# First tile of a two-layer encoder step: order of the first loads, a root table ahead of time, and tap sums on GpSimd

## The chip, the cores and the metric

The kernel runs on one core of one Trainium2 chip, written against the engines directly, each with its own list of instructions and semaphores between them. The metric is the device time of one execution in microseconds, median over runs.

## The reference

One inference step of a two-layer trunk over 512 new frames and 32 frames of a running stream, with 1024 channels, all in fp32. Each layer is a mixer and then PEER, a lookup of experts:

```
p = rms_norm(x) @ w_in            # cuts: pool u, conv value, conv gate, short h, b, c
y_a = pool_mixer(u)               # causal means over 2, 4, 8, 16 frames, small matrices
z = c_val * sigmoid(c_gate)
zc = causal_depthwise(z, width 31)
y_b = silu(layer_norm(zc + b_dw, ln_g, ln_b))
y_c = s_b * causal_depthwise(s_c * s_h, width 3)
x = x + concat(y_a, y_b, y_c) @ w_out
# PEER on t = rms_norm(x): 8 heads x 16 experts of 16384 for each token
s = (t @ w_q) . sub_keys;  ids, gates = top 16 of the sums of two top 16, softmax
x = x + sum_k gates * gelu(t . expert_u[ids]) * expert_v[ids]
```

The outputs are the final norm of x and the last rows that each causal operation needs next time.

## The kernel before, in words

The 544 frames are five tiles, four of 128 frames and the 32 of the running stream, so with two layers ten items. For each item all engines run through 42 ticks of mixer and routing; the experts' rows (4 KB each) of the item before are gathered beside it. GpSimd issues these gathers, 2176 of them, one row of `rows` (a ring of 13) at a time for all partitions. VectorE makes the dot products with `expert_u` rows, TensorE sums the `expert_v` rows into `acc`.

Only the first item's mixer has nothing beside it. All engines have an order of their own for it, written by hand, and the change touches nothing else. In `before.py` that order is this.

SP (its list starts with `load_x(0)`) issues x, 16 small loads of gains and taps (`load_params`), both layers' keys, the four blocks of `w_pool`, then `w_out` and `w_q`, all on one queue, with no wait but that for the cleared `w_pool` (line 485). ScalarE issues the four quarters of `w_in` (line 761) on its own queue. After that ScalarE makes the mean square and the root for the norm (`rms_std`, lines 633 and 635), and scales x (line 642).

TensorE turns the gains (`params`), then the normed x (tick TURN_X), and projects value and gate out of `w_in` as its quarters land (`first_projection`, line 1024). Then `taps()` turns the conv taps, biases and layer-norm parameters, u is projected (line 1032), the five remaining groups (`project`, line 837), the last one (PROJ_C, line 888), and the small pool matrices (line 901).

VectorE makes the GLU once the sigmoid is there (line 1391), copies the turned taps to `chan` (`channels`, line 1161), and does 31 taps of the depthwise convolution for two of the three channel chunks (line 1189), in between the pool windows and the short convolution (`short_conv`, lines 1235 to 1250). For the third chunk ScalarE makes the 31 products `z * w` in `prod`, which lies in rows 5 to 8 of the still empty ring (`first_products`, line 749), and TensorE sums them by 31 matmuls with the identity (`first_conv`, line 1039). VectorE adds the bias while it copies the sum to `zc` (line 1401).

From there TensorE goes on with the output projection, eight chunks of `w_out` in all (`project_out`, line 828): chunk 0, the sum for the layer norm's mean (MEAN, line 908), chunk 1, the sum for the variance (VAR, line 923) and chunk 7, chunks 5 and 6, then 2, 3 and 4, which need the SiLU of the normed convolution (line 691). VectorE and ScalarE centre, square, take the root and normalise in between. x1 (line 1432) starts the second norm, whose root has a table load ahead of it in ScalarE (line 635). TensorE turns the keys meanwhile (`turn_keys`), then the normed x1, and makes queries (line 1051) and scores. VectorE picks the top 16 (from line 1263), and with the first 32 expert numbers of each token GpSimd starts to gather (line 617). Each engine works its list strictly in order.

Of the kernel before, what the change touches and what calls it, by code (L numbers as in the profile page):

```python
# [6 lines left out]
ALU = mybir.AluOpType  # L7
# [66 lines left out]
def build(nc, A, O):  # L74
# [158 lines left out]
    with ExitStack() as ctx:  # L233
        def sb(name, shape, dt=F32):
            return ctx.enter_context(nc.sbuf_tensor(name, shape, dt))
# [4 lines left out]
        def sem(name):  # L240
            return ctx.enter_context(nc.semaphore(name))
# [34 lines left out]
        hsum = sb("hsum", [P, HEADS])  # L276
        rcnt = sb("rcnt", [P, CP, TOPK])
        eps = sb("eps", [P, 1])
        x_mid = nc.dram_tensor("x_mid", [SEQ + LS, D], F32).ap()
        keys_1 = nc.dram_tensor("keys_1", [P, HEADS * NK], F32).ap()  # L280

# [32 lines left out]
        def tri(ap):  # L314
            return ap.rearrange("p (c t) -> p c t", t=P)
# [10 lines left out]
            o = 512 * half + 256 * (pair == 3) + NK * h  # L326
            return (psA, acc, psB, psB)[pair][:, o:o + NK]

        p_u0, p_c2 = tri(psH[:, 0:256]), acc[:, 512:640]

        TAPS = HC // CONV_TICKS + 1

# [12 lines left out]
        s_u0 = sem("first_u_made")  # L345
        s_pAt = sem("u_val_gate_by_token_made")
        s_pAc = sem("u_val_gate_by_token_copied")
        s_p2 = sem("first_tap_products_made")
        s_c2 = sem("first_tap_sums_made")
        s_prmT = sem("params_turned")  # L350
        s_prmS = sem("params_stored")
        s_gfin = sem("g_final_loaded")
# [99 lines left out]
        def _(sp):  # L452
# [19 lines left out]
            def load_w_out(l):  # L472
                sp.dma_start(w_out[:, :, :], A["w_out"][l].rearrange("(c p) n -> p c n", p=P)).then_inc(s_wout, 16)
# [4 lines left out]
            def load_keys():  # L478
                for l in range(DEPTH):
                    sp.dma_start(rows[:, 2 + l, :].rearrange("p (h q d) -> p h q d", h=HEADS, q=2),  # L480
                                 A["sub_keys"][l].rearrange("h q n d -> n h q d")).then_inc(s_kld, 16)

            def load_w_pool(l):
                sp.wait_ge(s_wpz, 1)
                for g in range(len(WINDOWS)):
                    r = 64 * (g % 2)
                    sp.dma_start(w_pool[r:r + 64, g // 2, r:r + 64], A["w_pool"][l, g]).then_inc(s_wp, 16)

            def load_x(m):
                if m:  # L490
                    sp.wait_ge(s_xst, 16 * m)
                    sp.wait_ge(s_xn2, m)
                    if turned(m - 1, 1):
                        sp.wait_ge(s_qtT, turned(m - 1, 1))
                if layer(m):
                    sp.wait_ge(s_xost, stored(above(m)))
                for q in range(loads(m)):
                    n = width(m)
                    sp.dma_start(xb[q * n:(q + 1) * n, :], x_source(m)).then_inc(s_x, 16)
# [73 lines left out]
                    sp.dma_start(xb[:, :], A["g_final"].rearrange("(a d) -> a d", a=1).partition_broadcast(P))\  # L573
                        .then_inc(s_gfin, 16)

            load_x(0)
            load_params()
            load_keys()
            load_w_pool(0)
            load_w_out(0)  # L580
            load_w_q(0)
            for tick in range(TICKS):
                mixer(0, tick)
            for n in range(ITEMS + 2):
# [7 lines left out]

        @block.gpsimd
        def _(pool):
            nc.gpsimd.memset(w_pool[:, :, :], 0.0).then_inc(s_wpz, 1)
            nc.gpsimd.memset(ident[:, :], 0.0).then_inc(s_const, 1)
            nc.gpsimd.iota(iota_i[:, :], pattern=[[1, TOPK]], base=0, channel_multiplier=0).then_inc(s_const, 1)
            pool.wait_ge(s_const, 2)
            nc.gpsimd.affine_select(out=ident[:, :], in_=ident[:, :], compare_op=ALU.not_equal, fill=1.0,
                                    base=0, pattern=[[-1, P]], channel_multiplier=1).then_inc(s_const, 1)  # L600
            for at, (kind, m, i) in enumerate(FETCHES):
                j = at % RING
                if kind == "u":
                    if i % SPICK == 0:
                        pool.wait_ge(s_ids, routed(m, i // SPICK))
                    table, index = eu, ids[:, i:i + 1]
                else:
                    if i == 0:
                        pool.wait_ge(s_idsT, m + 1)
                    a, b = place(m, i)  # L610
                    t = per_band(m) * a + b
                    table, index = ev, idsT[:, m % 2, t:t + 1]
                if at == RING - 1:
                    pool.wait_ge(s_sc2, 1)
                if at >= RING:
                    pool.wait_ge(s_free[j], at // RING)
                nc.gpsimd.indirect_dma_start(out=rows[:, j, :], out_offset=None, in_=table[:, :],  # L617
                                             in_offset=bass.IndirectOffsetOnAxis(ap=index, axis=0))\
                    .then_inc(s_row[j], 16)

        @block.scalar
        def _(act):
# [122 lines left out]
            def first_products():  # L745
                act.wait_ge(s_z, 1)
                act.wait_ge(s_prmS, 1)
                for k in range(HC + 1):
                    step(nc.scalar.activation(prod[:, k, :], zbuf[:, CC - 1, k:k + P], ACT.Copy,
                                              scale=chan[:, 0, CC - 1, k:k + 1]))  # L750
                settle()
                act.sem_inc(s_p2, 1)

            def first_queries():
                for pair in range(HEADS // 2):
                    act.wait_ge(s_qry, pair + 1)
                    nc.scalar.copy(qT0[:, 2 * pair:2 * pair + 2, :], q0[pair])\
                        .then_inc(s_qT, 1)

            for j in range(4):  # L760
                act.dma_start(w_in[:, 2 * j:2 * j + 2, :],
                              A["w_in"][0, 2 * j * P:(2 * j + 2) * P, :].rearrange("(c p) n -> p c n", p=P))\
                    .then_inc(s_win[j], 16)
            act.wait_ge(s_ones, 1)
            for tick in range(SCORES):
                mixer(0, tick)
                if tick == GATE_SIGMOID:
                    first_products()
                if tick == NORM2:
                    keep_keys()  # L770
            first_queries()
# [15 lines left out]
        def _(pe):  # L787
# [231 lines left out]
            def first_projection():  # L1019
                pe.wait_ge(s_hT, 1)  # L1020
                for k in range(DC8):
                    pe.wait_ge(s_win[k // 2], 16)
                    for c in range(CP, DC8):
                        last = nc.tensor.matmul(psB[:, c * P:(c + 1) * P], w_in[:, k, c * P:(c + 1) * P], hT[:, k, :],
                                                start=k == 0 and c in (CP, 4), stop=k == DC8 - 1,
                                                skip_group_check=True)
                last.then_inc(s_pA, 1)
                taps()
                pe.wait_ge(s_gnS, 1)
                for k in range(DC8):  # L1030
                    for c in range(CP):
                        last = nc.tensor.matmul(p_u0[:, c, :], w_in[:, k, c * P:(c + 1) * P], hT[:, k, :],
                                                start=k == 0 and c == 0, stop=k == DC8 - 1, skip_group_check=True)
                last.then_inc(s_u0, 1)

            def first_conv():
                pe.wait_ge(s_p2, 1)
                for k in range(HC + 1):
                    last = nc.tensor.matmul(p_c2, ident[:, :], prod[:, k, :], start=k == 0, stop=k == HC)
                last.then_inc(s_c2, 1)  # L1040

            def first_queries():
                pe.wait_ge(s_hT2, 1)
# [30 lines left out]
                scores(3).then_inc(s_sc2, 1)  # L1076

            params()
            pe.wait_ge(s_ones, 1)
            for _ in mixer(0, TURN_X):  # L1080
                pass
# [3 lines left out]
                    pass  # L1085
            for _ in mixer(0, POOL_MIX):
                pass
            first_conv()
            pe.wait_ge(s_yc, 1)
            pe.wait_ge(s_yp, 1)  # L1090
            project_out(0, 0, True, False)
            for _ in mixer(0, MEAN):
                pass
            project_out(0, 1, False, False)
            for tick in (VAR, OUT_B, OUT_C):
                for _ in mixer(0, tick):
                    pass
            turn_keys()
# [22 lines left out]
        def _(dve):  # L1121
            steps = [0]

            def step(ins):
                ins.then_inc(dve_step, 1)
                steps[0] += 1
# [236 lines left out]
            def mixer(m, tick):  # L1363
# [32 lines left out]
                if CONV <= tick < CONV + CONV_TICKS:  # L1396
                    yield from taps(m, taps_of(tick))
                    if tick == CONV + CONV_TICKS - 1:
                        if m == 0:
                            dve.wait_ge(s_c2, 1)  # L1400
                            step(nc.vector.tensor_scalar(zc[:, CC - 1, :], p_c2, chan[:, l, CC - 1, BIAS:BIAS + 1], None,
                                                         ALU.add))
                        settle()
                        dve.sem_inc(s_zc, 1)
                if tick == SHORT:
# [76 lines left out]
                    pass  # L1482
            for _ in histories(0):
                pass
            for _ in mixer(0, GLU):
                pass
            channels()
            for tick in (CONV, HISTORY, CONV + 1, CONV + 2, SHORT, CONV + 3):
                for _ in mixer(0, tick):
                    pass  # L1490
# [53 lines left out]
```

## Time and profile before

| | us |
|---|---|
| median of 3 runs | 3112.31 |
| lowest, highest | 3111.12, 3113.97 |
| profiled execution | 3113.23 |
| its span, first to last instruction | 3111.2 |
| TensorE busy | 2183.4 (70%) |
| VectorE busy | 2169.3 (70%) |
| GpSimd busy | 2046.4 (66%) |
| moved by DMA | 1201.35 MB, 386 GB/s |

The profile is that of one execution. In its rows PE is TensorE's matmul and PEld its weight load, DVE is VectorE, ACT ScalarE, POOL GpSimd and SP SyncE; a q behind an engine is its sequencer, where DMAs are issued. An fp32 matmul shows as two matmul instructions. L12 is line 12 of the kernel. Times are from the span's start. In brackets stands how long the engine had been idle, and what ended that.

### The profile page before, as it was taken

The numbers are of one execution on the slowest core, as the hardware profiler recorded it, in microseconds if no ns is written. First come the engines' busy times: TensorE is split into PE (matmuls) and PEld (weight loads), VectorE is DVE, ScalarE is ACT, GpSimd is POOL, SyncE is SP. The second block draws the span as 40 slices with busy tenths as digits, with TensorE's granted clock in tenths as the row PEclk, the third lists the DMA queues.
The fourth block names the chain that finished last, engine by engine and source line by source line (L and its number), as shares of the span: only waits on it lengthen the run. The fifth ranks groups of instructions, "written<-read, shape, count | busy, mean of one in ns | idle before, by whom it ended". The sixth has DMA issues, their size and how long they took to land.

```text
span 3111.2 us, 23586 instructions
## 1 busy us (share of the span) xinstructions
PE 2183.4 (70%) x7198; PEld 754.9 (24%) x7198; DVE 2169.3 (70%) x5644; ACT 268.8 (9%) x515; POOL 2046.4 (66%) x2184
## 2 busy tenths in 40 slices
PE   7231797558877975488976477848997737675599
PEld 6211222222322221122322122312332212110122
DVE  4899478996777886727279997883718999646500
ACT  2110110100000000010100100001011010000000
POOL 0357467767776775566767677777676767767675
PEclk9665898879998987699988688969998868887799
DMA  6589899999999999999999999999999999999998
GB/s 246 199 315 409 313 370 409 410 410 409 392 409 407 401 410 411 394 404 387 409 375 390 392 401 408 409 405 408 385 410 366 406 392 409 410 401 410 401 410 344
DMA packets 331689, 1201.35 MB, mean 386 GB/s; under 512 B 40994, under 2 KB 41386, under 8 KB 329514
## 3 DMA queue, kind: packets, MB, share of 16 engines
q0 software_dynamic: 313344, 1140.99, 93.1%
q1 hardware_dynamic: 17130, 49.94, 4.2%
q10 hardware_dynamic: 1088, 8.91, 0.7%
q8 instruction: 57, 0.93, 0.1%
q14 instruction: 70, 0.57, 0.0%
HBM read 1188.82 MB, written 10.87 MB: 386 GB/s over the span
## 4 chain that ended last, share of the span: by engine, by line
PE 29%; DVE 23%; DMA 21%; POOL 18%; issue 8%; ACT 1%; ACTq 0%; DVEq 0%; POOLq 0%
PE acc L1013 19%; POOL rows L617 18%; DMA rows<-in_expert_v,idsT 17%; DVE rows L1461 9%; DMA rows<-in_expert_u,ids 3%; PE psA L828 2%; PE psB L956 2%; DVE psB L1189 2%; PE psA L881 2%; DVE work L1276 1%; DVE work L1269 1%; DVE work L1266 1%; PE psB L864 1%; DVE work L1310 1%; DMA w_in_sb<-in_w_in 1%
## 5 line engine op out<-in xcount | busy, mean ns | idle before, releaser
L1013 PE MATMUL acc<-rows,strip 128*32 128x512 f32 x4352 | 1408.4, 636 | 427.4 <-DMA rows<-in_expert_v,idsT 401.6
L1461 DVE CUSTOM_DVE_ANT_0 rows<-rows,psH 128x1024 f32<-128x1024 f32 x1088 | 1289.6, 1219 | 290.9 <-DMA rows<-in_expert_u,ids 268.4
L617 POOL DMA_INDIRECT rows<-in_expert_u,ids x1088 | 1020.2, 938 | 566.8 <-issue 299.8
L617 POOL DMA_INDIRECT rows<-in_expert_v,idsT x1088 | 1025.1, 942 | 475.0 <-issue 301.3
L1013 PEld LDWEIGHTS acc<-rows,strip 128*32 128x32 f32 x4352 | 336.1, 113 | 1404.5 <-issue 732.5
L828 PE MATMUL psA<-w_out_sb,hT 128*128 128x512 f32 x320 | 166.4, 667 | 55.5 <-ACTq L694 40.1
L1189 DVE SCALAR_TENSOR_TENSOR psB<-zbuf,chan,psB 128x128 f32<-128x128 f32 (+1 forms) x841 | 201.8, 330 | 1.7 <-DVE work L1212 1.2
L1468 DVE TENSOR_TENSOR x_out<-acc,x_out 128x1024 f32<-128x1024 f32 x10 | 12.2, 1222 | 238.3 <-PE acc L1013 237.9
L864 PE MATMUL psB<-w_in_sb,hT 128*128 128x512 f32 x288 | 143.5, 649 | 48.5 <-DVE hT L1170 48.5
L956 PE MATMUL psB<-w_q_sb,hT 128*128 128x512 f32 x288 | 140.2, 636 | 32.3 <-DVE hT L1170 32.3
L881 PE MATMUL psA<-w_in_sb,hT 128*128 128x512 f32 x288 | 131.9, 605 | 0.0
L828 PEld LDWEIGHTS psA<-w_out_sb,hT 128*128 128x128 f32 x320 | 64.5, 213 | 153.2 <-issue 93.7
L1263 DVE MAX8 work<-psB 128x8 f32<-128x128 f32 x72 | 16.1, 286 | 122.2 <-PE psA L982 107.6
L735 ACT COPY strip<-coefT 128x8 f32<-128x8 f32 x136 | 27.2, 205 | 811.9 <-PE acc L1013 811.2
L864 PEld LDWEIGHTS psB<-w_in_sb,hT 128*128 128x128 f32 x288 | 57.3, 208 | 139.1 <-issue 89.8
L1461 DVE DVE_READ_ACCUMULATOR2_ANT dots<- 128x1 f32 x1088 | 89.9, 83 | 0.0
L956 PEld LDWEIGHTS psB<-w_q_sb,hT 128*128 128x128 f32 x288 | 55.8, 202 | 119.7 <-issue 81.0
L789 PE MATMUL psB<-ident,hT 128*128 128x128 f32 x80 | 16.6, 374 | 94.5 <-ACT hT L642 94.5
L881 PEld LDWEIGHTS psA<-w_in_sb,hT 128*128 128x128 f32 x288 | 53.2, 193 | 74.8 <-issue 74.8
L1432 DVE TENSOR_TENSOR x_mix<-psA,x_mix 128x1024 f32<-128x1024 f32 x10 | 12.2, 1224 | 58.7 <-PE psA L828 58.5
L888 PE MATMUL psB<-hT,w_in_sb 128*128 128x128 f32 (+1 forms) x160 | 21.2, 290 | 44.4 <-DVEq L1392 44.4
L789 PE MATMUL psA<-ident,gates 128*128 128x128 f32 x1 | 0.5, 474 | 70.7 <-DVEq L1330 70.7
(185 smaller groups left out, 1341.7 us busy)
## 6 DMA issues: line engine op xcount, KB each, us to landing
rows<-in_expert_u,ids POOLq DMA_INDIRECT x1088, 11.3
rows<-in_expert_v,idsT POOLq DMA_INDIRECT x1088, 10.5
w_in_sb<-in_w_in ACTq DMA_DIRECT2D x4, 2176.0 KB, 18.0
w_in_sb<-in_w_in SPq DMA_DIRECT2D x4, 2176.0 KB, 23.4
w_out_sb<-in_w_out SPq DMA_DIRECT2D x2, 4096.0 KB, 18.7
w_q_sb<-in_w_q SPq DMA_DIRECT2D x2, 4096.0 KB, 24.7
x_out<-x_mid SPq DMA_DIRECT2D x10, 512.0 KB
x_mid<-x_mix SPq DMA_DIRECT2D x8, 512.0 KB, 6.6
```

The source lines that it names most:

```text
L617: nc.gpsimd.indirect_dma_start(out=rows[:, j, :], out_offset=None, in_=table[:, :], in_offset=bass.IndirectOffsetOnAxis(ap=index, axis=0))\
L828: last = nc.tensor.matmul(psA[:, half:half + 512], yT[:, c, :], w_out[:, c, half:half + 512], start=start, stop=stop)
L864: last = nc.tensor.matmul(psB[:, half:half + 512], hT[:, k, :], w_in[:, k, half:half + 512], start=k == 0, stop=k == DC8 - 1, skip_group_c ...
L881: nc.tensor.matmul(psA[:, half:half + 512], hT[:, k, :], w_in[:, k, D + half:D + half + 512], start=k == 0, stop=k == DC8 - 1, skip_group_ ...
L956: last = nc.tensor.matmul(psB[:, half:half + 512], hT[:, k, :], w_q[:, k, half:half + 512], start=k == 0, stop=k == DC8 - 1, skip_group_ch ...
L1013: last = nc.tensor.matmul(acc[LS * a:LS * (a + 1), half:half + 512], strip[:, first:first + LS], rows[:, at % RING, half:half + 512], star ...
L1189: step(nc.vector.scalar_tensor_tensor(out=to[:, c, 0:L], in0=z, scalar=w, in1=p_conv[:, c, 0:L], op0=ALU.mult, op1=ALU.add))
L1266: step(nc.vector.max_index(out_i[:, 0:8], out_v[:, 0:8], values))
L1269: step(nc.vector.match_replace(r, out_v[:, 0:8], values, LOWEST))
L1276: step(nc.vector.max_index(out_i[:, 8:16], out_v[:, 8:16], r))
L1310: step(nc.vector.tensor_tensor(onehot[half], abf[:, half, :, :].unsqueeze(3).to_broadcast([P, 2, TOPK, TOPK]), iota_f[:, 0:TOPK].unsqueeze ...
L1461: nc.vector.tensor_tensor_reduce(rows[:, j, :], rows[:, j, :], psH[:, :], 1.0, 0.0, ALU.mult, ALU.add, dots[:, r:r + 1]).then_inc(s_free[j ...
```

## The change

It has four parts, all in the order for the first item.

1. x is the first load on ScalarE's queue, ahead of the four quarters of `w_in`. SP issues gains, taps and `w_pool`, then waits until the last quarter of `w_in` has landed, and issues `w_out`, `w_q` and the keys after it.
2. TensorE turns the taps right behind the gains, ahead of x, and VectorE copies them to `chan` ahead of the GLU.
3. ScalarE makes a root of one column (`root_table`) before the first norm and again behind the first item's SiLU, so that its table is loaded there.
4. The 31 products of the third chunk are summed by GpSimd instead of TensorE: five adds that each fold the upper half of the slices onto the lower, with a wait for the add before. The bias goes into ScalarE's first product. TensorE's chunks 1, 5 and 6 of the output projection move ahead of the mean, which now waits for GpSimd's sum.

```diff
@@ SP
-            load_x(0)
             load_params()
-            load_keys()
             load_w_pool(0)
+            sp.wait_ge(s_win[3], 16)
             load_w_out(0)
             load_w_q(0)
+            load_keys()
@@ GpSimd
+            def first_conv():
+                pool.wait_ge(s_p2, 1)
+                left = HC + 1
+                while left > 2:
+                    half = (left + 1) // 2
+                    nc.gpsimd.tensor_tensor(prod[:, 0:left - half, :], prod[:, 0:left - half, :],
+                                            prod[:, half:left, :], ALU.add).then_inc(s_p2, 1)
+                    left = half
+                    pool.wait_ge(s_p2, 1 + len([h for h in (16, 8, 4, 2) if h >= left]))
+                nc.gpsimd.tensor_tensor(zc[:, CC - 1, :], prod[:, 0, :], prod[:, 1, :], ALU.add).then_inc(s_c2, 1)
...
+            first_conv()
             for at, (kind, m, i) in enumerate(FETCHES):
@@ ScalarE
-                for k in range(HC + 1):
+                step(nc.scalar.activation(prod[:, 0, :], zbuf[:, CC - 1, 0:P], ACT.Identity,
+                                          bias=chan[:, 0, CC - 1, BIAS:BIAS + 1], scale=chan[:, 0, CC - 1, 0:1]))
+                for k in range(1, HC + 1):
...
+            def root_table():
+                nc.scalar.activation(junk[:, :], eps[:, :], ACT.Sqrt)
...
+            act.dma_start(xb[:, :], x_source(0)).then_inc(s_x, 16)
             for j in range(4):
...
             act.wait_ge(s_ones, 1)
+            root_table()
             for tick in range(SCORES):
                 mixer(0, tick)
...
+                if tick == SILU:
+                    root_table()
@@ TensorE
             params()
+            taps()
             pe.wait_ge(s_ones, 1)
...
-            first_conv()
             pe.wait_ge(s_yc, 1)
             pe.wait_ge(s_yp, 1)
             project_out(0, 0, True, False)
-            for _ in mixer(0, MEAN):
+            project_out(0, 1, False, False)
+            for _ in mixer(0, OUT_B):
                 pass
-            project_out(0, 1, False, False)
-            for tick in (VAR, OUT_B, OUT_C):
+            pe.wait_ge(s_c2, 1)
+            for tick in (MEAN, VAR, OUT_C):
@@ VectorE
-                        if m == 0:
-                            dve.wait_ge(s_c2, 1)
-                            step(nc.vector.tensor_scalar(zc[:, CC - 1, :], p_c2, chan[:, l, CC - 1, BIAS:BIAS + 1], None,
-                                                         ALU.add))
...
+            channels()
             for _ in mixer(0, GLU):
                 pass
-            channels()
```

The `taps()` inside `first_projection` goes, and so do TensorE's `first_conv` and the name `p_c2`.

## Rows read from the trace of the kernel before

**Rows 1.** One row of the page's 40 slices: busy tenths of the DMA engines

```profile
DMA  6589899999999999999999999999999999999998
```

**Rows 2.** Timeline, first gather (start, us, engine line op tiles)

```profile
106.66 1.09 POOL L617 DMA_INDIRECT rows<-in_expert_u,ids  x1 [104.83 <-DVEq L1333]
```

**Rows 3.** The chain that ended last, 0 to 54 us (start us, us, what)

```profile
2.28 26.40 DMA w_in_sb<-in_w_in
28.73 4.44 PE psB L1024 x24
33.17 0.49 PE acc L789 x6
...
51.73 1.79 PE psB L888 x16
```

**Rows 4.** Timeline, 53 to 77 us

```profile
53.80 7.09 PE L1039 MATMUL acc<-rows,ident 128*128 128x128 f32 x62
...
57.64 0.56 DVE L1250 TENSOR_TENSOR hT<-psA,hT 128x384 f32<-128x384 f32 x1
...
62.51 0.91 PE L908 MATMUL psB<-work,ones 128*128 128x128 f32 x6
...
65.64 9.61 PE L828 MATMUL psA<-w_out_sb,hT 128*128 128x512 f32 x22
...
67.86 1.26 ACT L691 ACTIVATE hT<-work,chan 128x128 f32<-128x128 f32 x3 [0.31 <-DVE work L1415]
...
76.15 1.23 DVE L1432 TENSOR_TENSOR x_mix<-psA,x_mix 128x1024 f32<-128x1024 f32 x1 [8.32 <-PE psA L828]
```

**Rows 5.** Timeline, 10 to 26 us

```profile
10.60 0.33 SPq L464 DMA_DIRECT2D rows<-in_w_sc  x1
...
12.13 1.94 PE L789 MATMUL psA<-ident,hT 128*128 128x128 f32 x8 [1.83 <-ACT hT L642]
...
15.39 6.97 PE L1024 MATMUL psB<-hT,w_in_sb 128*128 128x128 f32 x48 [1.32 <-DVE hT L1170]
...
22.75 2.95 PE L1024 MATMUL psB<-hT,w_in_sb 128*128 128x128 f32 x24 [0.39 <-DMA w_in_sb<-in_w_in]
```

**Rows 6.** DMA queues, 12:13 and 26:28 us (packets, MB, share)

```profile
q1 hardware_dynamic: 3, 0.00, 1.2%
...
q10 hardware_dynamic: 10, 0.04, 5.4%
```

**Rows 7.** Two stretches (busy by engine, granted clock, DMA share, GB/s)

```profile
28.00:30.00 2.00, 1.27 (x6) 1.27 (x7) 0.00 (x0) 0.00 (x0) 0.00 (x0) 0.62 0.06 22
...
84.00:86.00 2.00, 2.00 (x9) 2.00 (x10) 0.00 (x0) 0.00 (x0) 0.00 (x0) 0.50 0.80 326
```

**Rows 8.** Timeline, ScalarE's tap products, and GpSimd's operations of the start

```profile
0.99 0.20 POOL L596 MEMSET ident<- 128x128 f32 x1
...
1.24 0.13 POOL L597 IOTA iota_i<- 128x16 int32 x1
...
1.54 0.29 POOL L599 TENSOR_SCALAR_AFFINE_SELECT ident<-ident 128x128 f32<-128x128 f32 x1 [0.17 <-POOL iota_i L597]
...
34.99 9.17 ACT L749 ACTIVATE rows<-zbuf,chan 128x128 f32<-128x128 f32 x31 [1.29 <-DVE chan L1161]
```

**Rows 9.** Timeline, 78 to 91 us

```profile
78.57 1.28 ACT L635 ACT_TABLE_LOAD   x1
...
81.59 1.09 PE L789 MATMUL psB<-ident,hT 128*128 128x128 f32 x8 [3.74 <-ACT hT L642]
...
84.00 6.65 PE L1051 MATMUL psB<-hT,w_q_sb 128*128 128x128 f32 x32 [1.32 <-DVE hT L1170]
```

**Rows 10.** Timeline of ScalarE, two roots of the end

```profile
2771.10 1.05 ACT L633 ACTIVATE work<-x_out 128x1024 f32<-128x1024 f32 x1
...
2772.28 0.29 ACT L635 ACTIVATE stat<-stat,eps 128x1 f32<-128x1 f32 x1
```

**Rows 11.** DMA issues until 120 us (KB each, us to landing)

```profile
w_out_sb<-in_w_out SPq DMA_DIRECT2D x1, 4096.0 KB, 13.2
```

More of the change, by code:

```diff
@@ L278, in build @@
         eps = sb("eps", [P, 1])
+        junk = sb("junk", [P, 1])
         x_mid = nc.dram_tensor("x_mid", [SEQ + LS, D], F32).ap()
@@ L327, in scores0 @@
             return (psA, acc, psB, psB)[pair][:, o:o + NK]
-        p_u0, p_c2 = tri(psH[:, 0:256]), acc[:, 512:640]
+        p_u0 = tri(psH[:, 0:256])
         TAPS = HC // CONV_TICKS + 1
@@ L347, in build @@
         s_pAc = sem("u_val_gate_by_token_copied")
-        s_p2 = sem("first_tap_products_made")
-        s_c2 = sem("first_tap_sums_made")
+        s_p2 = sem("first_tap_products_made_and_halved")
+        s_c2 = sem("first_tile_last_conv_done")
         s_prmT = sem("params_turned")
@@ L1027, in first_projection @@
                 last.then_inc(s_pA, 1)
-                taps()
                 pe.wait_ge(s_gnS, 1)
@@ L1034, in first_projection @@
                 last.then_inc(s_u0, 1)
[L1036 to L1040, printed above, removed]
             def first_queries():
```

## The prediction

> **What bounds the kernel now.** I first read the slices of the page. From the third slice of 40 on the 16 DMA engines are busy for 80% and more of each [rows 1]: the expert gathers fill the run. Every edit lies before the first gather, which starts at 106.66 us, held until then by VectorE's expert numbers [rows 2]. Nothing after it is changed, and everything after it is timed from it, so a microsecond won or lost ahead of it is one of the total. The question is only when that gather starts.
>
> Ahead of it I followed the chain of waits. It runs through the last quarter of w_in (26.40 us until it has landed, at 28.69), 24 projection matmuls (4.44), the six tap transposes (0.49), TensorE without a gap to the third projection's end (51.73 + 1.79 = 53.52) [rows 3], the first convolution's sums on TensorE until 60.89, and the output projection, whose last sum lets VectorE make x1 at 76.15 (call that E) [rows 4]. Then come the second norm, the queries and the top-16 work.
>
> **x first, and w_in alone.** Before, x is the first load on SP's queue. TensorE turns the normed x at 12.13, starts projecting at 15.39 and is level with w_in at 22.75 [rows 5]. The change puts `taps()` ahead of that turn. It waits for ten small loads, of which SP issues the last at 10.60 [rows 5]. SP's queue q1 serves only 3 packets in the whole microsecond from 12 us [rows 6], beside w_in's: the one-row loads crawl. The keys' packets behind them show from 15 us, so I put the taps' landing before at about 15. Without x's 0.5 MB ahead of them on their queue (its bytes fill q1 until about 5) it comes about 3 us sooner: 12.3, with ends 10.6 and 15. The turn starts after the six tap transposes, at 13.1; from its 12.13 to the projection's 15.39 is 3.26, so the projection starts at 16.4, a microsecond later than now. An earlier x and root table are thus hidden by this wait.
>
> The last w_in packets are those of a tail: 10 packets in 26 to 28 us [rows 6], while q1 moves keys. Keys move behind w_q, and w_out cannot start before w_in. With no keys the bulk, over at about 25.9, could end a little sooner and the tail be shorter; I take 26.7 for the last landing (2.0 sooner), ends 25.9 and 28.1. TensorE needs 6.97 for the first half and 2.95 for the third quarter [rows 5]; before, it then idled from 25.69 to 28.73, 3.04. From 16.4 the three quarters give 26.3, and an idle of 0.4. The fourth quarter took 4.44 because the granted clock stood at 0.62 and lower after that idle [rows 7]; it now takes 2.95. First projection's end: 29.65 instead of 33.17, 3.5 gained; ends 28.9 and 32.0 (taps landing at 15).
>
> The tap transposes leave, 0.49, so all that TensorE does up to the third projection moves by 4.0: its end comes at 49.5. VectorE is not in the way: its taps start 3.9 sooner too, with the copy of the channel parameters ahead of the GLU.
>
> **The tap sums.** 62 matmul instructions (7.09) leave TensorE [rows 4]. The same 31 slices become five GpSimd adds over 15, 8, 4, 2 and 1 slices, 30 x 128 = 3840 columns. The trace has no two-input operation on GpSimd. Bounds: its select over 128x128 took 0.29 [rows 8], 2.3 ns a column with its fixed part, so 30 such pieces 8.7 us; the memset of the same size took 0.20 [rows 8], 6.0 us as lower end; the iota took 0.13 for 16 columns [rows 8], 8.1 ns a column, 31 us as upper end, far off because nearly all of it is fixed. The select is nearest in kind and size: 8.7 and some gaps, 10. ScalarE's products start with the GLU: now 34.99 [rows 8], then 31.0, ready at 40.3. GpSimd is done at 50, and the mean needs it only at about 63. Slack 13 us, cost nothing; upper end where it decides, below. The bias moves into ScalarE's first product, free beside this slack, and VectorE's bias add at the end of the taps goes.
>
> **What is late next.** TensorE now waits for the short convolution: its last VectorE op ended at 57.64 + 0.56 = 58.20 [rows 4], 4.7 after the third projection, hence now at 54.2. The output projection starts at 54.3 instead of 60.9. But four of its eight chunks (16 instructions) now stand ahead of the mean. At 9.61/22 = 0.43 each [rows 4] that is 6.9. And TensorE has idled 4.3 us (50.0 to 54.3) before them. In both places of this phase where it paused over 3 us the granted clock then was the low level, 1.2 GHz: 0.62 in 28 to 30 and 0.50 in 84 to 86 [rows 7]. What that cost: 4.44 - 2.95 = 1.5 once; the 32 query matmuls took 6.65 [rows 9] against 32/24 x 2.95 = 3.9 warm, 2.7 more. I add their middle, 2.1, with 0 and 3.4 as ends. The mean then starts at 54.3 + 6.9 + 2.1 = 63.3, where before it started at 62.51 [rows 4]: all that was gained so far is spent, and 0.8 besides.
>
> From the mean to SiLU's end it took 67.86 + 1.26 - 62.51 = 6.6 [rows 4], a chain of short steps on three engines, which stays: 69.9. Before, 76.15 - 69.12 = 7.0 of projection was still behind it. Now three chunks are, 12 instructions, 5.2, and 0.1 to start: E = 75.2 instead of 76.15. **Gain 0.9**, ends -2.7 (taps late by 2.3, low clock at 3.4) and 3.7 (w_in 0.7 better, clock kept).
>
> **The root table.** The load before the second norm's root, 1.28 us at 78.57 [rows 9], goes: it is made ahead, behind SiLU, while TensorE projects. Square stands between; the last tile shows a Square and a root 1.2 us apart with no load between them [rows 10], so Square doesn't throw the root's table out. **Gain 1.28**, straight on the path. At the start the same edit is hidden by the taps.
>
> **The queries.** TensorE idles 3.7 us there before the turn and 1.3 again before the queries [rows 9]. The first gap shrinks by 1.28. If the clock falls as now, the low stretch may be shorter or longer; middle of the two prices again 2.1 for 2.7: **gain 0.6**. If it holds, gain 2.7.
>
> **w_out, w_q, keys.** w_out took 13.2 from issue to landing [rows 11]. Issued behind w_in at 26.9 it lands by 40, w_q by about 53, keys by about 60 at the same rate; they are wanted at 54, 82 and 75. Behind SP's new wait on its queue stand these three and then the store of x1, far later. Cost nothing; cover 14 us for w_out. w_pool's four small loads come before the wait, wanted at 49.
>
> **Sum.** 0.9 + 1.28 + 0.6 = 2.8 us. The profiled execution took 3113.23 (span 3111.2 and 2.03 around it): 3110.4. The three runs' median lies 0.9 under it; from 3112.31 the sum gives **3109.5**.
>
> **Rivals.**
> 1. The clock holds before the queries, as the shorter gap could allow: gain 0.9 + 1.28 + 2.7 = 4.9, 3107.4. For it: idle of 2.4 and 1.3 with 1.1 of transposes between; against it: it fell with 3.7 and 1.3.
> 2. TensorE keeps the full clock into the output projection too: 2.1 more, 3107.4 alone, 3105.3 with the first. Against it: both pauses of 3 us lost it.
> 3. The taps land as late as before, at 15: the first projection ends 2.3 later and so does E: gain 0.5, 3111.8. For it: their queue crawled for as long as w_in moved.
>  A small form of the same is that GpSimd's last adds hold VectorE in the short convolution (49.6 to 54.2): adds of 128 to 256 columns, 0.3 to 0.6 us each by the select's rate, so 1 us at most: 3110.5.
>  A rule speaks for that form. The Trainium skill, SBUF — State Buffer, "Who interferes with whom", says that a VectorE instruction with two SBUF inputs and a GpSimd one that reads SBUF lock each other out for the whole instruction. The short convolution's tap operations are of that kind. The trace before has no GpSimd operation beside it, so it neither shows nor excludes this.
>  The Trainium skill, GPSIMD Engine Reference, "3.1 Elementwise", gives about 2.6 cycles at 1.2 GHz for each element of a two-input add; an estimate by it is 8.3 us for the 3840 columns, and the sum would be the same.
> 4. Slower: GpSimd's sum ends the wait for the mean. Place: TensorE's wait on it before the mean. From 40.3 to 63.3 are 23 us; it decides from 6.0 ns a column (the select's rate is 2.3) and eats the whole gain from 6.7. At the iota's rate the sum takes 31 us, and the mean starts 8 later: 3112.3 - 2.8 + 8 = 3117.5. For it: GpSimd has never run this operation here, and the rows bound it from far only. Against it: a factor of nearly three is missing.
>
> **How the numbers follow.** Forecast 46%, first rival 25%, second 10%, third 14%, of it 2% for its small form, fourth 5%. The runs of before lie within 1.7 us either way. 8 in 10: from 3104.0 (second with first, a low run, and the better w_in in part) to 3113.0 (third with a high run). What a measurement can tell is about 0.2%, 6.2 us, so faster than that needs 3106.1 or less: most of the second rival and a little of the first, 15%. Slower than 3118.5 needs rival 4 at its worst or something unseen: 4%. The rest is the same, 81%.
>
> **What would show it.** The first gather at about 103.9. Last w_in quarter landed at 26.7; turn of x after 12, held by the taps' loads; projection's end near 29.7 with the clock at 1.00. No tap sums on TensorE; a pause of about 4 us before the output projection and a low clock in it; the mean near 63.3, not sooner; E at 75.2. No table load between Square and root at 77. GpSimd done near 50. Wrong would be: a mean that waits for GpSimd, a gather before 100 or after 106.7, or a total that doesn't follow the first gather.

## The result: 15 us slower, from a wait in front of the first projection

The changed kernel takes 3127.34 us (median of 8 runs, 3125.97 to 3129.91), the kernel before 3112.45 beside it (8 runs). The ratio is 1.0049, its 95% interval 1.0038 to 1.0060. Forecast were 3109.5 in a range of 3104.0 to 3113.0. The profiled execution took 3127.97, its span 3126.0.

From the timeline of the changed kernel, in the columns of [rows 2]; between these rows others are left out:

```profile
5.03 1.01 ACT L647 ACTIVATE psA<-x_mix 128x1024 f32<-128x1024 f32 x1
...
31.02 0.85 PE L812 MATMUL acc<-ident,rows 37*128 37x37 f32 x6 [22.70 <-DMA rows<-in_w_sc]
31.80 1.97 PE L812 MATMUL psA<-ident,hT 128*128 128x128 f32 x8
35.08 13.45 PE L1047 MATMUL psB<-hT,w_in_sb 128*128 128x128 f32 x96 [1.32 <-DVE hT L1185]
...
59.20 8.84 POOL L602 TENSOR_TENSOR rows<-rows 128x1920 f32<-128x1920 f32 x4 [57.36 <-ACTq L768]
66.24 1.95 PE L911 MATMUL psB<-hT,w_in_sb 128*128 128x128 f32 x16
68.11 0.45 POOL L606 TENSOR_TENSOR work<-rows 128x128 f32<-128x128 f32 x1
72.99 9.52 PE L851 MATMUL psA<-w_out_sb,hT 128*128 128x512 f32 x16 [4.36 <-DVEq L1271]
82.35 0.83 PE L931 MATMUL psB<-work,ones 128*128 128x128 f32 x6
...
94.44 1.23 DVE L1443 TENSOR_TENSOR x_mix<-psA,x_mix 128x1024 f32<-128x1024 f32 x1 [6.85 <-PE psA L851]
96.88 0.29 ACT L649 ACTIVATE stat<-stat,eps 128x1 f32<-128x1 f32 x1
98.61 1.97 PE L812 MATMUL psB<-ident,hT 128*128 128x128 f32 x8 [2.46 <-ACT hT L656]
101.89 5.37 PE L1065 MATMUL psB<-hT,w_q_sb 128*128 128x128 f32 x32 [1.32 <-DVE hT L1185]
123.28 1.10 POOL L631 DMA_INDIRECT rows<-in_expert_u,ids  x1 [54.71 <-DVEq L1348]
```

The second row holds the cause. x is normed early (its Square begins at 5.03), but TensorE stands for 22.70 us in front of the tap transposes, "until DMA rows<-in_w_sc". The turn of x, at 12.13 in [rows 5], comes at 31.80. By then all of w_in has landed, and 96 instructions have still to run: they take 13.45 and end at 48.53, where before the last 24 ended at 33.17, 15.4 earlier. From there on nothing is far from forecast: x1 comes 45.9 us behind that end instead of 43.0 (76.15 - 33.17 before [rows 4]), 2.9 lost, and the first gather 28.8 behind x1 instead of 30.5, 1.7 won. The first gather comes at 123.28 against 106.66 [rows 2], 16.6 later, and the profiled execution is 14.7 longer. Two microseconds are given back somewhere in the gathers behind; runs of one kernel differ by as much as 4 to 5, and I did not follow it up.

What SP's queue (q1) does in the changed kernel shows in its DMA queues from 22 to 24 us and from 26 to 28 us (packets, MB, share of 16 engines), and in the row of 26 to 28 us, in the columns of [rows 7]:

```profile
q10 hardware_dynamic: 97, 0.84, 100.0%
q1 hardware_dynamic: 6, 0.01, 1.0%
...
DMA packets 13, 0.05 MB, mean 26 GB/s; under 512 B 3, under 2 KB 8, under 8 KB 8
...
q10 hardware_dynamic: 8, 0.04, 5.3%
q1 hardware_dynamic: 5, 0.01, 1.0%
```

```profile
26.00:28.00 2.00, 0.00 (x0) 0.00 (x0) 0.00 (x0) 0.00 (x0) 0.00 (x0) 1.00 0.06 26
```

With w_in at full rate q1 gets 6 packets in 2 us; with nearly all of w_in gone it still gets 5 in 2 us, and the 16 engines together are busy for 0.06: as much as one of sixteen. Of the 13 packets in those 2 us five are over 8 KB, w_in's, and five between 512 B and 2 KB, the size of a row of `w_dw` (384 fp32, 1.5 KB). So one engine is working off a backlog in which a small packet and one of w_in's alternate, some 0.4 us for a pair, and it ends both w_in and the taps. The two loads of `w_dw` have 62 rows; at 0.4 us each that is an estimated 25 us, and they were issued at 3.06 and 4.76.

### The profile page after: what moved, and what is told of

Its sections match the earlier page's. It is cut to its first block, busy times and chain, and to the rows that moved or that the text cites. A ratio compares the mean times of both kernels' runs of the same rounds, so it can differ in the third digit from the quotient of the medians.

```text
span 3126.0 us, 23466 instructions
## 1 busy us (share of the span) xinstructions
PE 2185.6 (70%) x7136; PEld 751.0 (24%) x7136; DVE 2169.0 (69%) x5643; ACT 268.0 (9%) x516; POOL 2055.2 (66%) x2189
## 4 chain that ended last, share of the span: by engine, by line
PE 29%; DVE 21%; POOL 20%; DMA 20%; issue 8%; ACT 1%; SPq 0%; DVEq 0%; ACTq 0%; POOLq 0%
POOL rows L631 20%; PE acc L1036 18%; DMA rows<-in_expert_v,idsT 17%; DVE rows L1472 9%; DMA rows<-in_expert_u,ids 3%; PE psA L851 2%; PE psB L979 2%; DVE psB L1204 2%; PE psB L887 2%; PE psA L904 1%; DVE work L1291 1%; DVE work L1284 1%; DVE work L1281 1%; DMA rows<-in_w_sc 1%; DVE work L1325 1%
## 5 line engine op out<-in xcount | busy, mean ns | idle before, releaser
L1278 DVE MAX8 work<-psB 128x8 f32<-128x128 f32 x72 | 16.1, 286 | 122.8 <-PE psA L1005 108.1
```

## Experiments

Medians in us. "Beside before" is the difference from the median of the kernel before, run beside each; the ratio is not the quotient of the two medians (for e8 that would be 0.9992). "Gather" is the start of the first gather in the profiled execution (106.66 before).

| run | edit | gather | total | beside before | ratio, 95% |
|---|---|---|---|---|---|
| changed kernel | all four parts | 123.28 | 3127.34 | +14.9 | 1.0049 (1.0038-1.0060) |
| e1_taps_back | without part 2 | 108.29 | 3113.38 | +1.5 | 1.0006 (0.9996-1.0015) |
| e2_taps_first | before + part 2 | 119.92 | 3125.73 | +13.8 | 1.0045 (1.0028-1.0062) |
| e3_split_taps | changed, w_dw as 16 + 15 rows | 109.34 | 3114.92 | +3.0 | 1.0009 (0.9999-1.0018) |
| e10_thirty_one | changed, w_dw as 30 + 1 rows | 110.92 | 3114.47 | +2.1 | 1.0006 (0.9996-1.0015) |
| e9_hold_w_in | changed, w_in behind the taps | 114.90 | 3119.56 | +7.2 | 1.0026 (1.0015-1.0036) |
| e4_split_before | before, w_dw as 16 + 15 rows | 104.15 | 3110.09 | -1.8 | 0.9996 (0.9987-1.0006) |
| e5_sum_alone | before + part 4 | 110.36 | 3115.19 | +3.3 | 1.0011 (1.0002-1.0020) |
| e6_root_alone | before + part 3 | 104.28 | 3109.91 | -2.0 | 0.9993 (0.9984-1.0002) |
| e7_mended_gpsimd | changed, mended, early mean | 103.85 | 3109.33 | -2.6 | 0.9991 (0.9982-1.0000) |
| e8_mended_tensor | before + parts 1, 3, split | 102.31 | 3109.42 | -2.5 | 0.9988 (0.9979-0.9997) |
| e11_warm | e7 + matmuls in the pause | 105.66 | 3109.79 | -2.6 | 0.9991 (0.9982-1.0000) |
| e12_root_split | before + part 3, split | 102.84 | 3109.00 | -3.4 | 0.9991 (0.9982-1.0000) |

### Which part costs the 15 us

e1_taps_back takes the second part out of the changed kernel, e2_taps_first puts it alone into the kernel before:

```diff
             params()
-            taps()
             pe.wait_ge(s_ones, 1)
@@ first_projection
                 last.then_inc(s_pA, 1)
+                taps()
                 pe.wait_ge(s_gnS, 1)
@@ VectorE
-            channels()
             for _ in mixer(0, GLU):
                 pass
+            channels()
```

> The changed kernel with its second part undone: TensorE turns the taps behind the first projection again, and VectorE copies them behind the GLU. Theory (the taps' loads are late, and x waits behind them): x is turned at about 10 us, the projection starts near 13.5, the last quarter of w_in still lands near 29.3 (the changed kernel's 29.3, with the keys already gone from beside it), the first projection ends near 33.7, and the first gather comes 14 to 15 us before the changed kernel's 123.28, near 109; total near 3114. Rival (x or the taps' position does not matter, GpSimd's sum and the new order of the output projection cost the 15 us): the first gather stays near 123, total near 3127.

> The kernel before with the second part alone: taps turned ahead of x. Theory: the ten loads of taps end only with w_in, near 30 us or later (x stands ahead of them on SP's queue here, the keys behind), so the first projection starts near 34 to 36 and runs its 96 instructions in 13.4: end 47 to 49 instead of 33.17, total 3126 to 3128. Rival (the taps are late in the changed kernel only through w_pool's loads or the missing x on the queue): they land near 15, the projection starts at 19, total near 3113.

Timeline of e1_taps_back, then of e2_taps_first:

```profile
10.47 1.94 PE L812 MATMUL psA<-ident,hT 128*128 128x128 f32 x8 [1.83 <-ACT hT L656]
...
29.25 4.31 PE L1047 MATMUL psB<-hT,w_in_sb 128*128 128x128 f32 x24 [3.35 <-DMA w_in_sb<-in_w_in]
```

```profile
30.89 0.85 PE L789 MATMUL acc<-ident,rows 37*128 37x37 f32 x6 [20.22 <-DMA rows<-in_w_sc]
```

Both went as the theory has it. Without the second part the total falls from 14.9 us above before to 1.5, at 1.0006 (0.9996 to 1.0015); with nothing but it the kernel before rises to 1.0045 (1.0028 to 1.0062). x on another queue and the keys out of the way do not matter: the taps land at 30.89 here and at 31.02 in the changed kernel. e1 also shows that w_in's tail is not the keys': with the keys behind w_q its last quarter still lands at 29.25, 28.1 us after w_in's first issue, against 28.69 before [rows 3], 27.9 after it.

### Why the taps are late

The 31 rows of w_dw are one transfer, and so are each bias and gain of the layer norm. e3_split_taps cuts w_dw in two, for both layers:

```diff
-                    sp.dma_start(taps[TAP:TAP + HC + 1, :], A["w_dw"][l]).then_inc(s_prm, 16)
+                    sp.dma_start(taps[TAP:TAP + 16, :], A["w_dw"][l, 0:16, :]).then_inc(s_prm, 16)
+                    sp.dma_start(taps[TAP + 16:TAP + HC + 1, :], A["w_dw"][l, 16:HC + 1, :]).then_inc(s_prm, 16)
@@
-                pe.wait_ge(s_prm, 16 * 5 * DEPTH)
+                pe.wait_ge(s_prm, 16 * 6 * DEPTH)
```

e10_thirty_one cuts at 30 instead of 16. e9_hold_w_in leaves the loads and holds w_in:

```diff
             act.dma_start(xb[:, :], x_source(0)).then_inc(s_x, 16)
+            act.wait_ge(s_prm, 16 * 5 * DEPTH)
             for j in range(4):
```

> The changed kernel with each layer's 31 rows of w_dw loaded as 16 rows and 15 rows instead of one transfer of 31. Theory (31 rows have no common divisor with the 16 DMA engines, so one engine carries all 62 packets and takes turns with w_in's 8.7 KB packets, about 0.37 us for each turn): the packets spread, the taps land near 13 to 17 instead of 31.0, the last quarter of w_in near 26.3 instead of 29.3, the first projection ends 30 to 34 instead of 48.5; total 3110 to 3114. Rival (small loads are late for any shape while w_in moves, or because SP issues them late): the taps land near 30 again and the total stays at 3127.

> The changed kernel with w_dw's 31 rows loaded as 30 rows and 1 row. Theory (a transfer is dealt to as many of 16 engines as divide its rows: 15 for 30 rows, one for 31): the 30 rows spread two to an engine, the taps land a turn or two for each layer later than with 16 and 15, at 17 to 19, total 3115 to 3116. Rival (any transfer of more than 16 rows that 16 does not divide goes through one engine): they land near 31 as in the changed kernel, total 3127.

> The changed kernel with ScalarE's four w_in loads held until the ten loads of taps have landed. Theory (the 62 packets of w_dw are slow only because each waits for one of w_in's 8.7 KB packets on their one engine): with nothing beside them they land by 9 to 12 us instead of 31.0; w_in then needs its 24 us and ends near 35, the first projection near 38, total 3116 to 3119. Rival (the one-engine transfer is slow by itself, or SP is late): they land past 20 us, total above 3127.

The tap transposes in e3_split_taps, e10_thirty_one and e9_hold_w_in, and in the last one the final quarter of w_in:

```profile
17.30 0.85 PE L813 MATMUL acc<-ident,rows 37*128 37x37 f32 x6 [7.98 <-DMA rows<-in_w_sc]
```

```profile
18.16 0.85 PE L813 MATMUL acc<-ident,rows 37*128 37x37 f32 x6 [8.84 <-DMA rows<-in_w_sc]
```

```profile
10.24 0.85 PE L813 MATMUL acc<-ident,rows 37*128 37x37 f32 x6 [4.72 <-DMA rows<-in_w_sc]
...
10.22 2.04 ACTq L782 DMA_DIRECT2D w_in_sb<-in_w_in  x4
...
35.44 4.53 PE L1048 MATMUL psB<-hT,w_in_sb 128*128 128x128 f32 x24 [3.79 <-DMA w_in_sb<-in_w_in]
```

Two more transfers, with the same bytes, move the landing from 31.0 to 17.3, so it is neither SP's issue nor small loads as such. 30 rows and 1 do nearly as well as 16 and 15, so it is not the length either. It is the number 31. The Trainium skill gives the rule, in DMA: Bandwidth & Descriptors, "Why a DMA increments its semaphore by 16 and not by 1": a transfer is spread over the largest number of engines up to 16 that divides its outer dimension, and over one if nothing does. The three runs agree (31.0, 17.3, 18.2), and so does the share of 0.06 above. Without w_in beside them the same 31-row loads land at 10.2, so each packet is quick by itself: the 21 us are turns behind w_in's packets. The totals were less well met: e3 came out at 3114.9 (3110 to 3114 expected; its taps landed 0.3 outside the range and the last quarter of w_in at 27.5 instead of 26.3), e9 at 3119.6 (3116 to 3119 expected; TensorE stood for 3.79 us before the last quarter and then took 4.53 for it).

e9 gives w_in's own time too: 25.2 us from its first issue to the last landing with almost nothing beside it, against 28.1 in the changed kernel (1.16 to 29.3, when SP goes on behind its wait for w_in) and 27.9 before (0.74 to 28.69). In e3 and e10, where nothing but the shape of `w_dw` differs from the changed kernel, SP goes on at 27.47 and 27.62 instead of 29.34: the engine with the taps' packets ends w_in 1.7 to 1.9 us late. The rest of the difference from e9 is not split further; x's 0.5 MB and the other small loads moved beside w_in there. e4_split_before makes the cut of e3 alone in the kernel before.

> The kernel before with the same split of w_dw's rows and nothing else. Theory (the one engine that carries the 62 packets is also the one that ends w_in late): the last quarter of w_in lands near 26.3 instead of 28.69 though the keys still move beside it, TensorE idles under 1 us before it and keeps the clock, first projection ends near 29.5 instead of 33.17, first gather near 103, total 3108.5. Rival (the keys stretch w_in's tail): nothing moves, 3112.4.

```profile
27.96 2.94 PE L1025 MATMUL psB<-hT,w_in_sb 128*128 128x128 f32 x24 [1.01 <-DMA w_in_sb<-in_w_in]
```

The landing came only 0.7 sooner than 28.69, a third of what the theory gave it. The keys still move beside w_in here, which may be why; e12 and e8, without and with the new load order, have it at 27.76 and 27.42. But TensorE idled 1.01 instead of 3.04 and kept its clock (2.94 for the quarter instead of 4.44), and the gather came 2.5 earlier. The ratio, 0.9996 (0.9987 to 1.0006), does not prove the gain by itself.

### What the other parts are worth

e5_sum_alone is the diff of part 4 on the kernel before, e6_root_alone that of part 3.

> The kernel before with the fourth part alone: GpSimd sums the products, TensorE's chunks 0, 1, 5 and 6 stand ahead of the mean. Theory (the new order costs more than the 7 us of tap sums give): first projection's end stays at 33.2 and the third at 53.5, the output projection starts at 58.3 instead of 60.9 but at the low clock, the mean near 67, x1 at 78.5 to 79.7 instead of 76.15; first gather near 109, total 3114 to 3115.5. Rival (the 7 us taken off TensorE are a gain of some size, as the 2.5 us earlier start suggests): x1 at 74, total 3110.

> The kernel before with the third part alone, both roots of one column. Theory (the second table load is on the path, the first hidden): no load between Square and root at 77; the normed x1 comes 1.28 earlier, first gather at 105.4, or up to 2 earlier still if TensorE keeps its clock over the shorter pause; total 3110 to 3111. Rival (hidden behind TensorE or the keys' copies): first gather at 106.7, total 3112.

Timeline of e5_sum_alone:

```profile
57.10 9.98 PE L843 MATMUL psA<-w_out_sb,hT 128*128 128x512 f32 x16 [4.34 <-DVEq L1263]
66.92 0.83 PE L923 MATMUL psB<-work,ones 128*128 128x128 f32 x6
...
79.01 1.23 DVE L1435 TENSOR_TENSOR x_mix<-psA,x_mix 128x1024 f32<-128x1024 f32 x1 [6.85 <-PE psA L843]
```

Timeline of e6_root_alone:

```profile
78.45 0.19 ACT L634 ACTIVATION_READ_ACCUMULATOR psA<-x_mix 128x1 f32 x1
78.67 0.29 ACT L636 ACTIVATE stat<-stat,eps 128x1 f32<-128x1 f32 x1
...
82.81 5.47 PE L1058 MATMUL psB<-hT,w_q_sb 128*128 128x128 f32 x32 [1.32 <-DVE hT L1177]
```

Part 4 costs 3.3 us (1.0011, 1.0002 to 1.0020). The 16 instructions ahead of the mean take 9.98 behind a pause of 4.34 us, 3.1 more than the 6.9 they need at 2.4 GHz, and x1 stands at 79.01 though the first projection ended 1.2 sooner here than before (at 31.96): 47.1 us behind it instead of 43.0. Part 3 brings 2.4 of gather: 1.28 of load, and 1.2 because the queries take 5.47 instead of 6.65. In the total it shows as 2.0, which its interval (0.9984 to 1.0002) does not prove.

e7_mended_gpsimd is the changed kernel with the split, with the taps behind the projection, and with the mean back in its old place:

```diff
             project_out(0, 0, True, False)
-            project_out(0, 1, False, False)
-            for _ in mixer(0, OUT_B):
-                pass
             pe.wait_ge(s_c2, 1)
-            for tick in (MEAN, VAR, OUT_C):
+            for _ in mixer(0, MEAN):
+                pass
+            project_out(0, 1, False, False)
+            for tick in (VAR, OUT_B, OUT_C):
```

e8_mended_tensor is the kernel before with parts 1 and 3 and the split, TensorE still summing. e12_root_split leaves part 1 out of that as well. e11_warm is e7 with this ahead of the wait for the short convolution:

```diff
+            pe.wait_ge(s_wout, 16)
+            for half in (0, 512, 0, 512):
+                nc.tensor.matmul(psH[:, half:half + 512], ident[:, :], w_out[:, 0, half:half + 512], start=True, stop=True)
             pe.wait_ge(s_yc, 1)
```

> The changed kernel with w_dw split into 16 and 15 rows, the taps turned behind the first projection again, and the mean back behind chunk 0 of the output projection (GpSimd still sums, loads and roots as changed). Theory: last quarter of w_in at 27.2, first projection's end 30.2, output projection from 55.4 at the low clock at first, the mean at about 59.3, no wait for the SiLU, x1 at 73.0, first gather near 102, total 3107.5. Rival (the early mean waits for VectorE's last taps or for GpSimd and the gain is lost): x1 at 76 or later, total 3111 or more.

> The kernel before with the first part (load order), the third (root table) and the split of w_dw, TensorE still summing the products. Theory: as in the run beside it until the third projection; the tap sums cover the pause in which TensorE would lose its clock, so they cost only 2.5 us less that loss: x1 at 73.2, first gather near 102.5, total 3107.9, within 1 us of the version with GpSimd's sum. Rival (taking the sums off TensorE is what gains): 3 us or more above that version.

> The kernel before with the root table ahead and w_dw split, and x, the keys and w_out in their old places. Theory (the two gains add, the new load order is worth under 1 us once w_dw no longer ends w_in): first gather near 102.5, total 3108.3. Rival (the load order carries part of the gain of the two mended versions): first gather 104 or later, total 3110.

> The version with GpSimd's sum, split w_dw, taps behind the projection and the early mean, with eight matmul instructions (128x512, result unused, into psH) in the pause before the output projection; they add work and change no output. Theory (the pause costs the clock, 1.5 to 2.6 us of slow projection): granted clock 1.00 from 52 to 60 us, from the pause's end to x1 16.0 instead of 17.8, x1 41.2 us behind the first projection's end instead of 43.0, total 3107.5. Rival (that phase is bound by VectorE's last taps and the norm's chain, not the clock): x1 stays 43.0 behind, total 3109.3.

Timeline of e7_mended_gpsimd:

```profile
27.56 4.57 PE L1048 MATMUL psB<-hT,w_in_sb 128*128 128x128 f32 x24 [2.39 <-DMA w_in_sb<-in_w_in]
...
57.27 3.78 PE L852 MATMUL psA<-w_out_sb,hT 128*128 128x512 f32 x4 [4.35 <-DVEq L1272]
61.21 1.16 PE L932 MATMUL psB<-work,ones 128*128 128x128 f32 x6 [0.16 <-DVEq L1416]
...
75.10 1.23 DVE L1444 TENSOR_TENSOR x_mix<-psA,x_mix 128x1024 f32<-128x1024 f32 x1 [8.32 <-PE psA L852]
```

Timeline of e8_mended_tensor:

```profile
27.42 2.94 PE L1033 MATMUL psB<-hT,w_in_sb 128*128 128x128 f32 x24 [2.06 <-DMA w_in_sb<-in_w_in]
...
73.34 1.23 DVE L1441 TENSOR_TENSOR x_mix<-psA,x_mix 128x1024 f32<-128x1024 f32 x1 [8.32 <-PE psA L837]
```

Timeline of e11_warm, and its row for 62 to 64 us in the columns of [rows 7]:

```profile
52.63 3.60 PE L1106 MATMUL psH<-w_out_sb,ident 128*128 128x512 f32 x8
57.14 1.98 PE L852 MATMUL psA<-w_out_sb,hT 128*128 128x512 f32 x4 [0.91 <-DVEq L1275]
61.08 1.11 PE L932 MATMUL psB<-work,ones 128*128 128x128 f32 x6 [1.96 <-DVEq L1419]
61.98 3.42 PE L852 MATMUL psA<-w_out_sb,hT 128*128 128x512 f32 x4
```

```profile
62.00:64.00 2.00, 2.00 (x4) 0.97 (x4) 0.56 (x1) 1.16 (x2) 0.00 (x0) 0.50 0.00 0
```

e7, e8 and e12 come out at 3109.3, 3109.4 and 3109.0. In the profiles of e7 and e8 x1 is 43.0 us behind the first projection's end (75.10 - 32.13 and 73.34 - 30.36). e12 has the same 43.0, and so has the kernel before. So with the old place of the mean it makes no difference who sums the products: TensorE's 7 us fill the pause that it would otherwise wait out. The new load order is worth nothing measurable either: e12 does without it, and its gather comes 0.5 later than in e8. e7 missed its gather by 2 us, mostly because TensorE lost its clock ahead of the last quarter (4.57 instead of 2.94), which e8 kept after a pause only 0.3 shorter.

e11 missed. The filling held the clock for the first chunk (1.98 instead of 3.78), but the mean then waited 1.96 us for VectorE's last taps, the clock fell after that, and chunk 1 took 3.42. x1 came 44.4 behind the projection, later than in e7, and the total did not move. The rival had the cause, though not the 43.0: the start of the mean is set by VectorE. It comes 29.1 us behind the first projection's end in e7 and in e11 alike, 29.3 in e8. So in e7 the low clock behind the pause cost nothing, and keeping it in e11 only moved the low stretch behind the mean, where it cost 1.4.

The best versions come out below both kernels: e12 at 0.9991 (0.9982 to 1.0000) of before and e8 at 0.9988 (0.9979 to 0.9997), e12 with a split transfer and two one-column roots as its only edits; its interval touches 1, and only e8's excludes it.

## Why the prediction was wrong, by its steps

| step | forecast | changed kernel |
|---|---|---|
| taps landed | 12.3, ends 10.6 and 15 | 31.0 |
| w_in's last quarter landed | 26.7, ends 25.9 and 28.1 | 29.3 |
| first projection's end | 29.65 | 48.53 |
| from there to the third's end | 19.9 | 19.7 |
| to the output projection | 4.8 | 4.8 |
| four chunks, to the mean | 9.0 | 9.36 |
| mean to x1 | 11.9 | 12.1 |
| x1 to the first gather | 28.6 | 28.8 |
| GpSimd's sum | 10 | 9.4 |

**The step that failed** is the landing of the taps, in "x first, and w_in alone". Its third rival had the mechanism, a turn of x that waits for the tap loads, but gave it 2.3 us at most, because I held the 15 us for an upper end. Measured are 31.0. That number came from the first packets of the keys, which stand behind the taps on the queue. They did not mark the taps' end: the keys are spread over many engines (from 26 to 28 us of the kernel before q1 moves 1038 packets, 0.27 MB, at 72.8% of 16 engines) and overtook the taps' packets, which sat on one. Nor was it the one-row loads that crawled, as the prediction reads its 3 packets, but the two of 31 rows. The forecast without that step stands: its gain of 2.8, less the 18.9 us by which the first projection's end was missed, puts the gather 16.1 later; it came 16.6 later. The prediction's 13.1 for the turn is 0.3 more than its 12.3 and 0.49 give; the measured step is 0.78 (31.02 to 31.80), so nothing hangs on it.

The trace of before had the answer. Nothing there waited for the taps' loads. The only row that bounds their landing from above is the transposes' own, which ran at 33.17 [rows 3], so the honest upper end was 33. And the kernel before shows the backlog itself, from 28 to 29 us, when w_in's last packet has come; the prediction argued from 12 and 26 us alone [rows 6]:

```profile
DMA packets 15, 0.02 MB, mean 22 GB/s; under 512 B 1, under 2 KB 15, under 8 KB 15
## 3 DMA queue, kind: packets, MB, share of 16 engines
q1 hardware_dynamic: 14, 0.02, 5.7%
```

The reader is to see 14 packets of 512 B to 2 KB in that microsecond. The keys' are about 260 B by the count above; the rows of the ten loads that `taps()` waits for are 1.5 KB. So these loads are still on their way at 28 us, at 5.7% of 16 engines: about one engine again. The last taps' issue at 10.60 [rows 5] says nothing of that.

**The keys as the cause of w_in's tail** were wrong too (e1). The 2.0 us that their removal was to give did not come; w_in landed at 29.3 instead of 26.7, and what moves it is the split of `w_dw`, by 1.7 to 1.9 in the changed kernel (e3, e10) and by 0.7 in the kernel before (e4). In the changed kernel that miss cost nothing, because the taps landed later still.

**Right** were all durations behind the first projection, within 0.4 us each. The weight of part 4 was seen in working ("all that was gained so far is spent") but not taken alone: by e5 it is a loss of 3.3 us. The low clock behind the 4.36 us pause came as forecast (9.52 for the 16 instructions, 2.6 over 6.9, forecast 2.1), and so did a lower price of the queries, in part by luck: they took 5.37 (forecast 6.1), but the clock was already low in the turn ahead of them, 1.97 instead of the 1.09 of [rows 9]. Both together give 0.4, not the 0.6 of the sum, nor the 1.3 that the queries alone show. The saved table load is there (Square's last part ends at 96.85, the root starts at 96.88). GpSimd was done at 68.56, 13.8 us ahead of the mean; the fourth rival had no share. Nor had the locked port: GpSimd's last add ended at 68.56, before VectorE's first short-convolution step at 68.73, so this run does not test that rule.

My chance for slower by over 0.2% was 4%. The mechanism was on the list; the range it got was built from an inferred landing instead of from the only row that bounded it.

## What to carry to other kernels

A load that nothing waits for has no landing time in the trace; before a wait on it is moved forward, its upper bound is the first instruction that used it, and the DMA packets by size and time tell when it was really done. Count the rows of each small transfer: 31 rows go through one DMA engine and there take turns with whatever large load is under way, and cutting them into 16 and 15 costs one more issue. Work that covers a wait costs nothing while it fits into it, so moving it to another engine can give nothing (e7 and e8), and it can lose if the work that then follows a bare pause runs at the low clock on the path (e5: 9.98 instead of 6.9 for 16 instructions).

## What the runs showed of the hardware

- A 31-row transfer of 1.5 KB rows, two of them, landed at 31.0 beside w_in and at 10.2 without it; as 16 + 15 or 30 + 1 rows beside w_in at 17.3 and 18.2.
- For w_in's last quarter the granted clock was kept after idle times of 1.01 (e4), 1.95 (e5) and 2.06 us (e8): 24 instructions in 2.94. It fell after 2.25 (e11), 2.39 (e7) and 3.05 us (e6): 4.56 to 4.57. These are one profile each.
- Two-input adds on GpSimd over 15, 8, 4 and 2 slices took 8.84 us for 3712 columns, 2.4 ns a column. VectorE's 32 tap operations, which ran beside them, took 8.37 us against 8.36 in the kernel before.
